# A transformer's second block: the first layer's feed-forward hidden columns in six parts in place of two

## The chip, the cores and the metric

The kernel runs on one core of one Trainium2 chip. The metric is the device time of one launch in microseconds, as the median of the runs shown; lower is better. Names of engines: TensorE (PE in the rows, PEld its weight loads), VectorE (DVE), ScalarE (ACT), GpSimd (POOL), and SyncE (SP), whose queue issues all the transfers spoken of here.

## The reference, cut to what matters

Two transformer blocks of two layers each follow each other, all in float32: 512 tokens of width 1024, and in the second block's first layer 256 context tokens beside them, 768 rows in all. The change touches the feed-forward of that layer:

```python
def conv_ffn_2(h, w_up, conv_w, conv_b, w_down):
    u = h @ w_up
    up = jnp.pad(u, ((0, 0), (1, 1), (0, 0)))
    u = up[:, :-2] * conv_w[0] + up[:, 1:-1] * conv_w[1] + up[:, 2:] * conv_w[2] + conv_b
    a, b = jnp.split(u, 2, axis=-1)
    return (jax.nn.silu(a) * b) @ w_down
...
    h = h + mx[5] * conv_ffn_2(modulate(rmsnorm_2(h, norm2_g[l]), mx[3], mx[4]), w_up[l], conv_w[l], conv_b[l], w_down[l])
    if need_ctx:
        hc = hc + mc[2] * (yc @ w_out[l])
        hc = hc + mc[5] * conv_ffn_2(modulate(rmsnorm_2(hc, norm2_g[l]), mc[3], mc[4]), w_up[l], conv_w[l], conv_b[l], w_down[l])
```

The hidden width is 2816, 22 chunks of 128. The up projection makes two column groups for each chunk, gate and value; a three-tap filter runs along the tokens; silu(gate) x value is the hidden chunk; the down projection sums over the 22 chunks.

## The kernel before

**Layout and precision.** Activations lie feature by token: X is [128, 8, 768]. Every float32 product is made of three fast ones: each operand is split into a high and a low part (HH and HL for the normalised rows, GH and GL for the hidden chunks, WH and WL for the weights), and a chunk of a tile is high x high, low x high, high x low. For 768 rows an accumulator is a pair of PSUM banks with 384 columns in each, so a chunk of a tile is six matmuls (`pe_chunk`, line 1428 for the matmul).

**Tiles and units.** A `Segment` is one projection; a `Tile` is 128 output columns of it; a `Unit` is one weight load, at most 1024 columns of a ring of four slots in this run (`ring` 4). An up tile has 8 chunks and one unit, a down tile of 11 chunks has two units of 6 and 5. The accumulators are three, PS0, PS1 and PS3, taken in turn by the tiles of all segments; `tile.after` is the tile whose emptying (`acc_free`) the first chunk waits for.

**The stage.** `ffn2(0)` lists four segments: up of half 0 (22 tiles, gate and value in turn), down of half 0 (8 tiles over 11 chunks), the same for half 1. The down result of each half is multiplied by a modulation column and added onto X (`gated_by`, line 2762, three VectorE instructions for each tile). `together` says how many tiles at a segment's start run in turn, chunk by chunk, in `tensor`: three for up of half 0, one for the other three segments. A down segment waits at each chunk for the hidden chunk (`g_lo`, at `seg.ready + k + 1`).

**What the other engines do for a tile.** On each engine the work stands in the order of the tiles. SyncE loads unit u when unit u - 4 is done (`load`, line 1204). ScalarE makes WH (`split_high`, line 1212) and VectorE WL (`split_low`, line 1223) of the unit that is 3 ahead, before they take the tile itself. For an up tile ScalarE then writes the own tap (line 1346), VectorE adds the two other taps (line 1393, six instructions) and so frees the accumulator; after a value tile ScalarE takes silu (line 1353), VectorE multiplies (line 1402), ScalarE writes GH (line 1355) and VectorE GL (line 1404).

**The end of the stage.** The last tile of the last down segment runs in two column halves (`pe_last`): 512 columns over all chunks, then 256. The squares of X for the next normalisation are taken by ScalarE (line 349) after each tile of that segment and summed by GpSimd (line 358). TensorE makes the means from them: `mean_sums` (line 370) ahead of the last chunk of the first half, `mean` (line 375) at chunk 5 of the second. The next stage begins when ScalarE's reciprocal root and VectorE's normalisation (lines 822 and 833) of its first chunk are done.

## Time and profile before

| | us |
|---|---|
| median of 3 runs | 2853.71 (2847.22 to 2855.23) |
| the profiled execution | 2852.95 |
| its span in the trace | 2851.2 |
| TensorE busy | 2782.6 (98% of the span) |
| VectorE busy | 1773.5 (62%) |
| ScalarE busy | 1144.9 (40%) |
| GpSimd busy | 174.0 (6%) |

The page's first part gives these shares. Its slices show TensorE at nine tenths or more in nearly all of 40 equal slices and its granted clock at nine tenths or more in all of them. TensorE's records overlap: a matmul of 384 columns is listed with 0.33 us while the next begins 0.17 us later, so the pace is read from starts and not from durations. The stage of the change lies between 1612 and 2171 us of the span.

### The profile page before, as it was taken

The page shows a single profiled execution, that of the slowest core. Times are in us where ns is not written, and L with a number is a line of the kernel's source. Part 1 is how long each engine was busy: PE and PEld are TensorE (multiplying, and loading weights), DVE is VectorE, ACT ScalarE, POOL GpSimd, SP SyncE. Part 2 cuts the span into 40 slices and gives each one's busy share as a digit, 9 for nine tenths or more (in the row PEclk, how much of TensorE's full clock was granted, in tenths as well). Part 3 has the DMA queues.
Part 4 walks back from the last instruction along what each step waited for, and adds up shares of the span by engine and source line. Part 5 has one row for each costly group of instructions (what it writes and reads, how often), then busy time and mean ns, then how long its engine had stood idle before and what let it go on. Part 6 is the DMA issues. An engine that isn't in the chain of part 4 may idle for free. (4 is left out here: it accounts for less than half of the span.)

```text
span 2851.2 us, 35933 instructions
## 1 busy us (share of the span) xinstructions
PE 2782.6 (98%) x14587; PEld 2363.3 (83%) x14587; DVE 1773.5 (62%) x2721; ACT 1144.9 (40%) x1762; POOL 174.0 (6%) x187
## 2 busy tenths in 40 slices
PE   9999999999899999999999999999999999999998
PEld 7658888888477888899956899999998975788887
DVE  6678867678768777576676565335534147674563
ACT  5255524443545434342265343223323236543342
POOL 0101000010210000010030100000010002100001
PEclk9999999999999999999999999999999999999999
DMA  5303243343122342236510121121122121232322
GB/s 210 111 16 126 92 149 114 93 137 121 42 97 83 106 144 96 89 119 216 206 48 32 58 74 65 56 72 67 55 62 70 66 94 52 74 111 81 112 85 85
DMA packets 85205, 269.96 MB, mean 95 GB/s; under 512 B 9264, under 2 KB 14256, under 8 KB 84656
## 3 DMA queue, kind: packets, MB, share of 16 engines
q1 hardware_dynamic: 85040, 267.66, 28.1%
q8 instruction: 116, 1.90, 0.3%
q14 instruction: 49, 0.40, 0.0%
HBM read 265.52 MB, written 2.10 MB: 94 GB/s over the span
## 5 line engine op out<-in xcount | busy, mean ns | idle before, releaser
L1428 PE MATMUL PS<-HH,WH 128*128 128x512 f32 (+2 forms) x3148 | 1037.4, 361 | 18.0 <-DVE HL L833 6.1
L1428 PE MATMUL PS<-HL,WH 128*128 128x512 f32 (+2 forms) x3148 | 1025.9, 357 | 0.0
L1428 PE MATMUL PS<-HH,WL 128*128 128x512 f32 (+2 forms) x3128 | 1019.2, 357 | 0.0
L1223 DVE TENSOR_TENSOR WL<-STAGE,WH 128x1024 fp32r<-128x1024 f32 (+2 forms) x418 | 480.2, 1151 | 454.3 <-ACT WH L1212 453.7
L1428 PEld LDWEIGHTS PS<-HH,WH 128*128 128x128 f32 x3148 | 583.8, 188 | 94.3 <-DVE HL L741 9.6
L1212 ACT ACTIVATE WH<-STAGE 128x1024 fp32r<-128x1024 f32 (+2 forms) x420 | 407.7, 973 | 617.6 <-DMA STAGE<-in_w_down 265.0
L1428 PEld LDWEIGHTS PS<-HL,WH 128*128 128x128 f32 x3148 | 584.1, 188 | 64.7 <-issue 2.4
L1428 PEld LDWEIGHTS PS<-HH,WL 128*128 128x128 f32 x3128 | 580.5, 188 | 62.4
L1428 PE MATMUL PS<-GH,WH 128*128 128x512 f32 (+2 forms) x913 | 304.1, 362 | 0.0
L1428 PE MATMUL PS<-GH,WL 128*128 128x512 f32 (+2 forms) x913 | 302.4, 360 | 0.0
L1428 PE MATMUL PS<-GL,WH 128*128 128x512 f32 (+2 forms) x913 | 302.3, 360 | 0.0
L1428 PEld LDWEIGHTS PS<-GL,WH 128*128 128x128 f32 x913 | 169.2, 188 | 20.2 <-issue 0.2
L1428 PEld LDWEIGHTS PS<-GH,WH 128*128 128x128 f32 x913 | 169.3, 188 | 20.1 <-issue 0.2
L1428 PEld LDWEIGHTS PS<-GH,WL 128*128 128x128 f32 x913 | 169.2, 188 | 19.8
L1393 DVE SCALAR_TENSOR_TENSOR CV<-PS,VEC,CV 128x255 f32<-128x255 f32 (+1 forms) x174 | 88.4, 549 | 97.2 <-ACT CV L1346 95.6
L1355 ACT ACTIVATE GH<-CV 128x512 fp32r<-128x512 f32 (+1 forms) x88 | 60.4, 686 | 190.2 <-DVE CV L1402 190.2
L292 DVE SCALAR_TENSOR_TENSOR PS<-MODBUF,COND 128x1024 f32<-128x1024 f32 x86 | 106.7, 1241 | 46.0 <-DMA MODBUF<-in_w_mod 42.5
L1393 DVE SCALAR_TENSOR_TENSOR CG<-PS,VEC,CG 128x127 f32<-128x127 f32 (+3 forms) x172 | 88.1, 553 | 51.2 <-ACT CG L1346 49.5
L1404 DVE TENSOR_TENSOR GL<-CV,GH 128x512 fp32r<-128x512 f32 (+1 forms) x88 | 66.8, 759 | 66.2 <-ACT GH L1355 66.2
L358 POOL TENSOR_TENSOR SQSUM<-SQ,SQ 128x512 f32<-128x512 f32 (+1 forms) x8 | 12.2, 1524 | 1515.5 <-ACT SQ L349 1515.5
L1379 DVE TENSOR_TENSOR U<-PS,RSTD 128x512 f32<-128x512 f32 x88 | 60.6, 689 | 67.2 <-PE PS L1428 59.5
L292 DVE SCALAR_TENSOR_TENSOR PS<-MODBUF,X 128x1024 f32<-128x1024 f32 x74 | 95.0, 1284 | 3.3
(243 smaller groups left out, 2444.2 us busy)
## 6 DMA issues: line engine op xcount, KB each, us to landing
STAGE<-in_w_up SPq DMA_DIRECT2D x176, 512.0 KB, 3.2
MODBUF<-in_w_mod SPq DMA_DIRECT2D x96, 512.0 KB, 4.1
STAGE<-in_w_in SPq DMA_DIRECT2D x84, 512.0 KB, 3.6
STAGE<-in_w_down SPq DMA_DIRECT2D x64, 384.0 KB, 3.1
STAGE<-in_w_down SPq DMA_DIRECT2D x64, 320.0 KB, 2.9
STAGE<-in_w_out SPq DMA_DIRECT2D x32, 512.0 KB, 4.7
BM<-in_na_bias SPq DMA_DIRECT2D x24, 256.0 KB, 2.5
CR<-in_const_ret SPq DMA_DIRECT2D x2, 1152.0 KB, 5.2
```

Of the source, the lines that this page charges most:

```text
L292: dve.scalar_tensor_tensor(out=PS[2][:].rearrange("p (c j) -> p c j", c=DC), in0=MODBUF[2 * self.l + buf][:], scalar=1.0, in1=cond, op0=AL ...
L358: pool.tensor_tensor(SQSUM[:, t0:t0 + tn], first[:, t0:t0 + tn], SQ[c % 2][:, t0:t0 + tn], ALU.add).then_inc(sq_added.sem, 1)
L1212: act.activation(WH[unit.slot][:, 0:size], STAGE[unit.slot][:, 0:size], ACT.Copy).then_inc(w_hi.sem, 1)
L1223: dve.tensor_tensor(WL[unit.slot][:, 0:size], STAGE[unit.slot][:, 0:size], WH[unit.slot][:, 0:size].bitcast(F32), ALU.subtract).then_inc(w ...
L1355: act.activation(seg.gh[:, t // 2, 0:n], CV[:, 0:n], ACT.Copy).then_inc(g_hi.sem, 1)
L1379: dve.tensor_tensor(U[s][:, 0:n], self.whole(tile), RSTD[:, 0:n], ALU.mult).then_inc(acc_free.sem, 1)
L1393: ins = dve.scalar_tensor_tensor(out=buf[:, a0 + shift:a0 + shift + an], in0=src[:, a0:a0 + an] if seg.late else self.acc(tile, col, an), ...
L1404: dve.tensor_tensor(seg.gl[:, t // 2, 0:n], CV[:, 0:n], seg.gh[:, t // 2, 0:n].bitcast(F32), ALU.subtract).then_inc(g_lo.sem, 1)
L1428: ins = pe.matmul(self.acc(tile, col, tn, p), w[:, c:c + P], r[:, k, t0:t0 + tn], start=(k == 0 and m == 0 and not (joined and p)), stop=( ...
```

## The change

The stage's hidden columns are taken in six parts of 2, 4, 4, 4, 4 and 4 chunks. `ffn2(0)` now lists twelve segments, up and down of each part, all with `together=3`; GH4 and GL4 hold four chunks in place of eleven. The down weights lie in memory as eight tiles of all 22 chunks and a part reads its columns of them (`k_at`), so a down unit is 256 KB (128 KB in the first part). The second layer's segments stay, with the same sizes read from the new layout. In `pe_last` the first mean stands ahead of the last chunk where there are fewer than six. The diff also brings classes and functions for another way to form the up products from pairs of tiles (`Turned`, `Pair`, `sevens_...`, a flag `sevens`); no segment sets that flag, so nothing of it is issued, and it is left out here.

```diff
@@ class Segment
-                         halved=0, paired=False):
+                         halved=0, paired=False, at=None, k_at=0, sevens=False):
...
+                self.at, self.k_at, self.sevens = half * n if at is None else at, k_at, sevens
...
@@ load
-                             seg.weights[seg.first + unit.tile.t][:, unit.k0 * P:unit.k1 * P]
+                             seg.weights[seg.first + unit.tile.t][:, (seg.k_at + unit.k0) * P:(seg.k_at + unit.k1) * P]
...
@@ pe_last
-                    if k == (1 if direct else 4 if seg.tokens == SEQ else 5):
+                    if k == min(seg.kc - 1, 1 if direct else 4 if seg.tokens == SEQ else 5):
...
@@ ffn2
+            if l == 0:
+                edges = [0, 2, 6, 10, 14, 18, 22]
+                for part, (c0, c1) in enumerate(zip(edges, edges[1:])):
+                    last = c1 == FF // P
+                    segments += [
+                        Segment(a["w_up2"], 2 * c0, 2 * (c1 - c0), DC, HH, HL, TOK, kind="hidden",
+                                at=2 * c0, gh=GH4, gl=GL4, own=1, others=((0, 1), (2, -1)), vec=VEC2[0], tap_col=V2_CW,
+                                bias_col=V2_CB, together=3, prep=None),
+                        Segment(a["w_down2"], 0, DC, c1 - c0, GH4, GL4, TOK, k_at=c0, ready=c0, out_dve=gated_by(0, 5, TOK),
+                                squares=(lambda t: X[:, t, 0:TOK]) if last else None, halved=int(last), together=3)]
+                return segments
             for half in range(2):
...
@@ lay_out
-        w_down.append(down_tiles(v["w_down_2"][l]))
+        w_down.append(v["w_down_2"][l].reshape(FF // P, P, DC, P).transpose(2, 1, 0, 3).reshape(DC, P, FF))
```

In what follows PS0, PS1, PS3 are the accumulators, WH0 to WH3 the slots of weights, and the number behind a name is the program's. On TensorE, where the first down segment begins, the program before goes on with the chunks of one tile:

```order
L1428 MATMUL PS3<-HL_51,WH1_67 128x384 x2
L1428 MATMUL PS3<-HH_50,WL1_61 128x384 x2
L1428 MATMUL PS0<-GH_109,WH2_68 128x384 x2
L1428 MATMUL PS0<-GL_110,WH2_68 128x384 x2
L1428 MATMUL PS0<-GH_109,WL2_62 128x384 x2
L1428 MATMUL PS0<-GH_109,WH2_68 128x384 x2
```

The changed program, where the second part's down segment begins:

```order
L1588 MATMUL PS3<-GH4_114,WL1_61 128x384 x2
L1588 MATMUL PS0<-GH4_114,WH2_68 128x384 x2
L1588 MATMUL PS0<-GL4_115,WH2_68 128x384 x2
L1588 MATMUL PS0<-GH4_114,WL2_62 128x384 x2
L1588 MATMUL PS1<-GH4_114,WH0_66 128x384 x2
L1588 MATMUL PS1<-GL4_115,WH0_66 128x384 x2
L1588 MATMUL PS1<-GH4_114,WL0_60 128x384 x2
L1588 MATMUL PS3<-GH4_114,WH1_67 128x384 x2
L1588 MATMUL PS3<-GL4_115,WH1_67 128x384 x2
L1588 MATMUL PS3<-GH4_114,WL1_61 128x384 x2
L1588 MATMUL PS0<-GH4_114,WH2_68 128x384 x2
```

The first down tile's second chunk, which came next, now stands behind the first chunks of the second and the third tile, and the third uses the accumulator of the up tile just ended.

On TensorE, around the first mean in the last tile's second column half, the program before has:

```order
L1428 MATMUL PS<-GH,WL_62 128x256
L375 MATMUL PS<-SQ_73,MEAN 128x512
L1428 MATMUL PS<-GH,WH_68 128x256
L1428 MATMUL PS<-GL,WH_68 128x256
L1428 MATMUL PS<-GH,WL_62 128x256
L1428 MATMUL PS<-GH,WH_69 128x256
L1428 MATMUL PS<-GL,WH_69 128x256
```

and in the changed program:

```order
L415 MATMUL PS<-SQ_73,MEAN 128x512
L1588 MATMUL PS<-GH_114,WH_69 128x256
L1588 MATMUL PS<-GL_115,WH_69 128x256
L1588 MATMUL PS<-GH_114,WL_63 128x256
L1588 MATMUL PS<-HH,WH_66 128x512
```

Behind the mean there stood six chunks of 256 columns (18 matmuls) before the next stage's first product on HH; now there is one.

On VectorE, where a down segment gives way to an up segment (WL is the low part of a unit, X the adding onto X), the program before has:

```order
L1223 TENSOR_TENSOR WL_63<-STAGE_57,WH_69 128x1024
L1223 TENSOR_TENSOR WL_60<-STAGE_54,WH_66 128x1024
L2762 SCALAR_TENSOR_TENSOR X<-PS,MOD_99,X 128x384
L2762 SCALAR_TENSOR_TENSOR X<-PS,MOD_99,X 128x128
L2762 SCALAR_TENSOR_TENSOR X<-PS,MOD_99,X 128x256
L1223 TENSOR_TENSOR WL_61<-STAGE_55,WH_67 128x1024
L1393 SCALAR_TENSOR_TENSOR CG<-PS,VEC_0_84,CG 128x384
```

and the changed program, at the first of the parts with four chunks:

```order
L1383 TENSOR_TENSOR WL_62<-STAGE_56,WH_68 128x1024
L3193 SCALAR_TENSOR_TENSOR X<-PS,MOD_99,X 128x384
L3193 SCALAR_TENSOR_TENSOR X<-PS,MOD_99,X 128x128
L3193 SCALAR_TENSOR_TENSOR X<-PS,MOD_99,X 128x256
L1383 TENSOR_TENSOR WL_63<-STAGE_57,WH_69 128x1024
L1553 SCALAR_TENSOR_TENSOR CG<-PS,VEC_0_84,CG 128x384
```

One unit of 1024 columns stands ahead of the adding of each tile in both; the up segment behind now begins with three tiles in turn, whose accumulators are these tiles'.

## Rows read from the trace of the kernel before

**Rows 1.** Table of stretches: the stage; us, busy time (instructions) of engines, granted clock, DMA.

```profile
1612.00:2171.20 559.20, 554.67 (x3184) 548.36 (x3182) 274.32 (x460) 170.73 (x198) 11.86 (x6) 1.00 0.20 63
```

**Rows 2.** TensorE's waits, 1560 to 2100: line, releaser, us in total, times, longest.

```profile
PE PS L1428 <- DVE CG L1393: 0.2, 1, 0.2
```

**Rows 3.** Timeline of TensorE: start, us, instruction; two ends of 116 rows.

```profile
1939.80 0.51 PE L1428 MATMUL PS<-HL,WH 128*128 128x384 f32 x2
...
1979.67 0.51 PE L1428 MATMUL PS<-HH,WL 128*128 128x384 f32 x2
```

**Rows 4.** Timeline, last up tile of half 0: start, us, instruction, idle before, releaser.

```profile
1801.14 0.51 PE L1428 MATMUL PS<-GH,WH 128*128 128x384 f32 x2
...
1801.40 0.99 ACT L1346 ACTIVATE CV<-PS,VEC 128x768 f32<-128x768 f32 x1 [4.47 <-PE PS L1428]
...
1802.42 2.56 DVE L1393 SCALAR_TENSOR_TENSOR CV<-PS,VEC,CV 128x384 f32<-128x384 f32 x6 [4.51 <-ACT CV L1346]
...
1806.96 0.96 DVE L1404 TENSOR_TENSOR GL<-CV,GH 128x768 fp32r<-128x768 f32 x1 [0.91 <-ACT GH L1355]
```

**Rows 5.** Timeline, a unit of the next up segment, and the adding behind it.

```profile
1876.21 0.33 SPq L1204 DMA_DIRECT2D STAGE<-in_w_up  x1
...
1879.41 1.06 ACT L1212 ACTIVATE WH<-STAGE 128x1024 fp32r<-128x1024 f32 x1 [5.71 <-DMA STAGE<-in_w_up]
...
1880.50 1.22 DVE L1223 TENSOR_TENSOR WL<-STAGE,WH 128x1024 fp32r<-128x1024 f32 x1 [5.95 <-ACT WH L1212]
1881.65 1.26 DVE L2762 SCALAR_TENSOR_TENSOR X<-PS,MOD,X 128x384 f32<-128x384 f32 x3
```

**Rows 6.** Transfers by kind: count, KB each, median us from issue to landing.

```profile
STAGE<-in_w_up SPq DMA_DIRECT2D x176, 512.0 KB, 3.2
...
BM<-in_na_bias SPq DMA_DIRECT2D x24, 256.0 KB, 2.5
```

**Rows 7.** Timeline, the fourth up tile's start behind the first one's taps.

```profile
1640.58 2.31 DVE L1393 SCALAR_TENSOR_TENSOR CG<-PS,VEC,CG 128x511 f32<-128x511 f32 x4 [6.18 <-ACT CG L1346]
...
1642.95 0.62 PE L1428 MATMUL PS<-HH,WH 128*128 128x384 f32 x2 [0.20 <-DVE CG L1393]
1643.40 0.51 PE L1428 MATMUL PS<-HL,WH 128*128 128x384 f32 x2
```

**Rows 8.** Timeline, the stage's end on TensorE, then GpSimd's sums.

```profile
2155.78 0.39 PE L1428 MATMUL PS<-GH,WH 128*128 128x512 f32 x1
...
2162.63 1.45 PE L370 MATMUL PS<-SQSUM,MEAN 128*128 128x512 f32 x4
...
2164.62 0.27 PE L1428 MATMUL PS<-GH,WH 128*128 128x256 f32 x1
...
2166.41 1.02 PE L375 MATMUL PS<-SQ,MEAN 128*128 128x512 f32 x2
...
2171.20 0.50 PE L1428 MATMUL PS<-HH,WH 128*128 128x512 f32 x1 [1.63 <-DVE HL L833]
...
2175.57 0.50 PE L1428 MATMUL PS<-HH,WH 128*128 128x512 f32 x1 [0.57 <-DVE HL L833]
...
2146.76 1.84 POOL L358 TENSOR_TENSOR SQSUM<-SQSUM,SQ 128x768 f32<-128x768 f32 x1 [9.60 <-ACT SQ L349]
2158.20 2.61 POOL L358 TENSOR_TENSOR SQSUM<-SQSUM,SQ 128x768 f32<-128x768 f32 x1 [9.60 <-ACT SQ L349]
```

**Rows 9.** Table of stretches, an idle and what follows: us, TensorE busy, granted clock, DMA.

```profile
1612.75:1619.20 6.45, 3.75 (x9) 0.74 0.24 81
843.96:850.90 6.94, 4.40 (x19) 0.77 0.23 77
1436.36:1442.10 5.74, 3.71 (x19) 1.00 0.14 46
2345.98:2351.70 5.72, 3.74 (x12) 0.81 0.14 46
2169.57:2174.95 5.38, 3.69 (x14) 1.00 0.48 161
```

More of the change, by code:

```diff
@@ L1168, in __init__ @@
                 u = ring
-                for tile in tiles:
+                for tile in order:
+                    if tile.seg.sevens:
+                        if tile is tile.seg.pairs[-1].value:
+                            m = tile.units[0].u
+                            tile.seg.pairs[-1].gate.splits, tile.splits = [m + 1, m + 2], [m + 3]
+                            u = m + 4
+                        continue
                     while u < len(self.units) and u - ring < tile.units[-1].u:
-                        tile.splits.append(u)
+                        if not self.units[u].tile.seg.sevens:
+                            tile.splits.append(u)
                         u += 1
@@ new lines, in sevens_high @@
+            def sevens_high(self, act, pair, what):
+                n, first, last = pair.n, slice(0, D // 2), slice(D // 2, D)
+                if what == "gate":
+                    self.split_high(act, pair.g.u)
+                elif what == "value":
+                    act.wait_ge(s_raw.sem, s_raw.at(4 * n + 2))
+                    self.split_high(act, pair.v.u)
+                elif what == "third":
+                    act.wait_ge(s_raw.sem, s_raw.at(4 * n + 1))
+                    act.activation(MH[:, last], MR[:, last], ACT.Copy).then_inc(s_hi.sem, 1)
+                elif what == "second":
+                    act.wait_ge(s_raw.sem, s_raw.at(4 * n + 3))
+                    act.activation(MH[:, first], MR[:, first], ACT.Copy).then_inc(s_hi.sem, 1)
+                elif what == "fourth":
+                    act.wait_ge(s_raw.sem, s_raw.at(4 * n + 4))
+                    act.activation(FH[:], FR[:], ACT.Copy).then_inc(s_hi.sem, 1)
@@ new lines, in sevens_dve @@
+            def sevens_dve(self, dve, seg):
+                pairs = seg.pairs
+                for i, pair in enumerate(pairs):
+                    past = pairs[i - 1] if i else None
+                    nxt = pairs[i + 1] if i + 1 < len(pairs) else None
+                    if past:
+                        self.sevens_out(dve, seg, past)
+                        self.sevens_gate(dve, seg, past)
+                    dve.wait_ge(taken.sem, taken.at(2 * pair.n + 1))
+                    dve.wait_ge(p_done.sem, p_done.at(5 * pair.n + 3))
+                    dve.tensor_tensor(UB[:], pair.rows[:, 0:SIDE], pair.b, ALU.add).then_inc(joined_up.sem, 1)
+                    if nxt:
+                        self.sevens_low(dve, nxt, "third")
+                    else:
+                        for u in pair.gate.splits:
+                            self.split_low(dve, u)
+                    self.sevens_join(dve, pair)
+                    if nxt:
+                        for what in ("gate", "second", "fourth", "value"):
+                            self.sevens_low(dve, nxt, what)
+                self.sevens_out(dve, seg, pairs[-1])
+                for u in pairs[-1].value.splits:
+                    self.split_low(dve, u)
+                self.sevens_gate(dve, seg, pairs[-1])
@@ L1532, in scalar @@
                                 self.act_splits(act, tile)
+                            if seg.leads and tile is tiles[-1]:
+                                for what in ("gate", "third", "value", "second", "fourth"):
+                                    self.sevens_high(act, seg.leads, what)
+                            if isinstance(seg.prep, Turned):
+                                seg.prep.act_ahead(act, tile)
                             self.act_out(act, tile)
@@ L1560, in vector @@
                                 self.dve_splits(dve, tile)
+                            if ahead:
+                                for what in ("second", "fourth", "value"):
+                                    self.sevens_low(dve, ahead, what)
                             if seg.prep:
```

339 lines of the change are left out of this document (334 added, 5 removed).

## The prediction

> **What bounds the kernel now.** I read the page first: TensorE is busy 98% of the span (table above), so the time is TensorE's own work plus what it waits. Then the table of stretches, for the stage that the change touches, the feed-forward of the second block's first layer: 559.20 us of which TensorE is busy 554.67, at full granted clock; VectorE is busy 274 us of it and ScalarE 171 [rows 1]. The list of TensorE's waits has 0.2 us, once, for this stage up to 2100 [rows 2]; beside it stands the stage's start, 2.70 us idle ahead of its first product (6.45 less 3.75 in the first of [rows 9]). So the stage is TensorE's work with nothing to win but tenths, and every wait that the new order makes is paid in full.
>
> The unit of the sums is the **chunk step**, one 128-row chunk of one tile: three products on two column parts, six matmuls of 384 columns. Between the first and the last row of [rows 3] lie 115 pairs of matmuls in 39.87 us, 0.1733 us for one matmul; a step is 1.04 us. An up tile (8 steps) is 8.32 us, a down tile of 11 chunks 11.44, of 4 chunks 4.16, of 2 chunks 2.08.
>
> **What stays.** The matmuls are the same products: 42 more of 384 columns and 21 fewer each of 512 and 256, since the last tile, which runs in column halves, has 4 chunks and not 11. A matmul of 512 columns takes 0.228 us (30 of them in 6.85), one of 256 0.119 (15 in 1.79) [rows 8]. 42 x 0.173 = 7.3 us against 21 x (0.228 + 0.119) = 7.3. TensorE's work changes by nothing, which excludes a gain from it.
>
> **What is added beside the path.** Every down tile is added onto X by VectorE in three instructions, 1.26 us together [rows 5]; 48 such groups in place of 16 are 40 us of VectorE. The down weights come and are split in 48 pieces and not 32. VectorE is idle half of the stage, so on average this has room. What counts is where it stands when TensorE asks for an accumulator: there are three, used in turn, so a tile can begin only when VectorE has emptied the tile three before it.
>
> **The hand-over.** The last up tile before a down segment ends when the first product on GH is issued, 1801.14. ScalarE's own-tap pass starts at 1801.40, VectorE's six tap passes at 1802.42 and take 2.56, so the accumulator is free at 1804.98; the low half of the hidden chunk starts at 1806.96 and takes 0.9 [rows 4]. After a release TensorE starts 0.06 us later (1640.58 + 2.31 = 1642.89 against 1642.95), and the first pair after a wait takes 0.45 us and not 0.35, so a wait costs 0.10 more [rows 7, 3]. The accumulator is usable 3.90 us after the tile's end, the last hidden chunk 6.76. Before, the down tiles ran one by one: the tile that takes this accumulator came 22.9 us later and the chunk was asked for 10.4 us later. That was the cover.
>
> **Up to down, parts of four chunks.** Three down tiles now run in turn, chunk by chunk. Two steps (2.08 us) come first; the third needs the accumulator of the up tile just finished: 3.90 - 2.08 + 0.10 = **1.92 us** of waiting. The last chunk is asked for at 5.04 + 6.24 = 11.3 us, past 6.76, so it is covered.
>
> **Inside up.** After three up tiles in turn the fourth needs the first one's accumulator, and the first ended only two steps before the third: again 3.90 - 2.08 + 0.10 = **1.92 us**. Before, one up segment began three wide, and there the third tile's second column pass covered all but the 0.2 of [rows 2]; the other began with one tile. VectorE's backlog behind it (two more emptyings, two splits of 1.15, one gating) ends about 13 us after the third tile, while the sixth up tile asks at 18.6: covered. Five parts, two such waits each: 10 x 1.92 = **19.2 us**.
>
> **Down to up.** VectorE splits a weight tile ahead of emptying each down tile, and that split waits for a load that is issued when the tile before is done. Issue 1876.21, landed and begun by ScalarE 1879.41, split 1880.50, emptying begun 1881.65, 1.26 long [rows 5]; the 3.2 of landing are the median of the 176 loads of this size [rows 6]. With about 0.2 us ahead of the issue (as from 1801.14 to 1801.40 for ScalarE) and 0.06 behind, the accumulator of the last down tile is free 6.96 us after the tile before it ended. In parts of four chunks the third up tile asks at 4.16 + 2.08 = 6.24: 0.72 + 0.10 = **0.82 us**, four times, **3.3 us**. With 11 chunks per tile it asked far later.
>
> **The first part, two chunks.** Up is four tiles, and VectorE's splits there have only 256 columns. The third tile's accumulator is free about 0.5 us after the segment ends, in time. The fourth's at 3.90, where the third down tile asks at 2.08: 1.92. Then the second chunk is asked for at 5.04 and is there at 6.76: 1.82 with the restart. Together 3.74. A load of 128 KB is in no row of this shape; 256 KB lands in 2.5 us and 512 KB in 3.2 [rows 6], so 1.8 to 2.5, and I take 2.2, on the line through both. Its split lies between nothing and the 1.15 of 1024 columns [rows 5]; I take 0.45, by the columns and a fixed part. Then the fifth down tile waits for the second one's accumulator: 0.2 + 2.2, two splits, emptying and release are 4.6 us since the first tile's end, asked at 4.16, 0.5 with the restart. At the end of the part three loads of 512 KB, three splits of 1.15 and three emptyings follow each other while a tile takes only 2.08 us: the three first up tiles find their accumulators late by 0.8, 1.5 and 1.4, 3.6 us together (2 to 5, with the landing). Part one: 3.74 + 0.5 + 3.6 = **7.8 us**.
>
> **The end of the stage.** From the first matmul of the last tile to the first of the next stage pass 2171.20 - 2155.78 = 15.42 us [rows 8], and 33 x (0.228 + 0.119) = 11.5 of them are products. Now there are 4 chunks, 4.2 us; the other 7.3 move ahead of that point. The chain that ends there does not shorten with them. GpSimd's last sum of squares begins 2.42 after that first matmul and takes 2.61, where the one before took 1.84, so the sum is there at 4.3 to 5.1. Before, TensorE asked for it at 6.85 (2162.63); now after 9 x 0.228 = 2.05: it waits 2.2 to 3.0 us. The first column pass then ends 1.99 later (2162.63 to 2164.62), at 6.3 to 7.1, and from there to the next stage it is 6.58 us as before, bound by the last squares, the reciprocal root and the normalisation. So 12.9 to 13.7 in place of 15.42, with 7.3 moved out: +4.8 to +5.6. A weight split that stood inside VectorE's normalisation before is done earlier, which takes away the 0.57 wait of [rows 8] with its restart: net **+4.5**.
>
> **Clock.** With an idle of 2.70 us the granted clock was 0.74 over that idle and the 3.75 us behind it, so 0.26 x 6.45 = 1.7 us were lost on top; with 2.54 it was 0.77 over 6.94, 1.6 lost; with 1.98 and 2.03 us once 0.81 and once 1.00; with 1.69 it stayed 1.00 [rows 9]. Full is 2.4 GHz, the low level 1.2. The ten waits would show as idles of about 1.66 (the one that shows as 0.20 in [rows 7] cost 0.46), nearest to the one that kept its clock: I count none. The two idles at the end, 2.2 to 3.0 and about 3.7, I count as fallen: 0.8, as most of the first lies under other waits, and 1.7. End: **7.0**. The Trainium skill ("TensorE: Matmul & The Clock Gate", section "What's actually happening") says that half rate is the default and comes back after an idle window; read strictly, none of these waits but the last would lower the clock, and the sum would be some 1 to 2 lower. The 2.54 us of [rows 9], after which the clock did fall, speak against reading it so.
>
> **Sum.** 19.2 + 3.3 + 7.8 + 7.0 = 37.3 us on the profiled run's 2852.95 is 2890.3. That run lies 0.8 under the median; I predict **2891 us**, 1.3% slower.
>
> **Rivals.**
> 1. The clock falls at the ten waits too, at half of them or at all: +8.5 to +17, and in part one: 2899 to 2911. For it: one idle near 2 us lost 0.19 of its stretch. Chance 0.20.
> 2. No fall at all, 2.5 less: 2888. Against it the rows at 2.54 and 2.70. Chance 0.13. This is near what the Trainium skill's clock page gives.
> 3. The hand-overs are shorter than in the rows, or overlap more: 2862 to 2879. The place is VectorE's tap passes, 2.56 us at each of the ten waits. Chance 0.10.
> 4. VectorE becomes the bound in the narrow parts: load, both splits and emptying take some 5.2 us per down tile against 4.16. If they ran one behind the other it would cost 1.05 x 5 x 5 = 26 more, 2917. Against it: three accumulators give 12.5 us, and the loads overlap. Chance 0.05.
> 5. Not slower: were an accumulator handed on within 2.08 us, the price of the ten waits would be nothing, and with the end covered the time would be 2852. It decides at 3.90 against 2.08, and no row is that short. That the change is not what it says belongs here: it brings code for a scheme of seven products per pair, which would take work off TensorE, but the order of instructions holds the same products as before. Chance 0.04, of which 0.01 faster.
> The forecast, a fall at the end only, 2880 to 2898: 0.48.
>
> **Range.** 2879 to 2912 takes in the forecast, rivals 1 and 2 and the bounds of the loads. About 0.3% (8.6 us) is what a measurement can tell from no change: faster 0.01, same 0.03, slower 0.96.
>
> **What would show it.** In the new profile TensorE's waits in the stage should be: ten of some 1.7 us on the tap passes (CG and CV), four of under 1 us on the adding onto X, a group around the first part, one of 2 to 3 us on the GpSimd sum and a larger one on the normalisation. Matmul counts must stay. It is wrong if the ten waits are absent or over 3 us, if TensorE waits for weights, or if the granted clock over the stage is under 0.97.

## The result, and the profile after

The changed kernel takes 2899.97 us (median of 4 runs, 2896.88 to 2900.5), the kernel before beside it 2853.07: a ratio of 1.0165, with an interval of 1.0148 to 1.0183. It is slower by 46.9 us, where 37 were forecast. The profiled execution is the one at 2900.5, with a span of 2898.8.

The page's first part, of the changed kernel (engines' busy us, share, instructions): VectorE has 40 us more, as worked out for 48 addings in place of 16; TensorE has as many matmuls as before (14587), and its share fell from 98% to 96%.

```profile
PE 2795.9 (96%) x14587; PEld 2368.0 (82%) x14587; DVE 1813.7 (63%) x2833; ACT 1146.7 (40%) x1778; POOL 173.4 (6%) x187
```

The list of TensorE's waits from 1600 to 2230 (line, releaser, us in total, times, longest) stood at 0.2 us in the feed-forward before [rows 2]. L1588 is the matmul that was L1428, L1553 the tap passes, L3193 the adding onto X, L1564 the low half of a hidden chunk, L410 and L415 the two kinds of mean, L398 GpSimd's sum of squares, L873 a stage's normalisation:

```profile
PE PS L1588 <- DVE CV L1553: 10.0, 6, 1.7
PE PS L1588 <- DVE CG L1553: 8.5, 6, 1.7
PE PS L410 <- POOL SQSUM L398: 8.2, 1, 8.2
PE PS L1588 <- DVE HL L873: 6.1, 2, 3.4
PE PS L1588 <- DVE X L3193: 5.2, 7, 1.0
PE PS L1588 <- DVE GL L1564: 1.6, 1, 1.6
PE PS L415 <- ACT SQ L389: 0.4, 1, 0.4
```

The order of the list is the result in short. CV (ten us, the third down tile's accumulator) and CG (the fourth up tile's) are the ten hand-overs, one more CV in part one and the old 0.2 of CG; X is down to up and part one; the HL line is 2.71 us ahead of this stage and 3.41 ahead of the next; the third line, 8.2 us once, is the surprise, since 2.2 to 3.0 were forecast.

From the stage's first product to the next stage's first product passed 555.75 us before (1615.45 to 2171.20) and pass 599.85 now (1619.62 to 2219.47): 44.1 us arise in this stretch, of 47.6 between the spans of the two profiled executions. In the span the changed kernel comes to the stage 4.2 us later than the kernel before; the program ahead of it is the same, and over all the profiled kernels below that point lies between 1614.2 and 1619.6, so this is scatter of the executions.

The places, in TensorE's timeline of the changed kernel (start, us, instruction, idle before, releaser). First one hand-over of each kind in the second part, with the X wait behind it:

```profile
1707.07 0.62 PE L1588 MATMUL PS<-HH,WH 128*128 128x384 f32 x2 [1.66 <-DVE CG L1553]
...
1752.71 0.62 PE L1588 MATMUL PS<-GH,WH 128*128 128x384 f32 x2 [1.66 <-DVE CV L1553]
...
1786.92 0.62 PE L1588 MATMUL PS<-HH,WH 128*128 128x384 f32 x2 [0.65 <-DVE X L3193]
```

The ten are all 1.66 or 1.67, the four X waits behind the parts of four chunks 0.59 to 0.72. The CG rows of the five parts lie at 1707.07 and, four parts later, at 2125.80: 104.68 us a part. Its 96 chunk steps at 1.0401 are 99.85, so a part loses 4.83 us in its three waits; 1.92 + 1.92 + 0.82 = 4.66 were forecast. The table of stretches (us, TensorE, its weight loads, VectorE, ScalarE, GpSimd busy; then granted clock, DMA) shows that TensorE kept its full clock, 2.4 GHz, at such waits. The first two rows are the second part's CG and CV waits with what follows, the third is part one:

```profile
1705.40:1711.00 5.60, 3.94 (x23) 3.94 (x23) 4.86 (x11) 2.67 (x3) 0.00 (x0) 1.00 0.63 234
1750.00:1757.00 7.00, 5.34 (x32) 5.02 (x31) 5.05 (x9) 2.15 (x4) 0.00 (x0) 1.00 0.13 38
1660.00:1666.50 6.50, 5.71 (x19) 5.71 (x20) 3.27 (x8) 0.46 (x2) 0.00 (x0) 0.53 0.14 38
```

Part one in the timeline:

```profile
1657.86 0.62 PE L1588 MATMUL PS<-GH,WH 128*128 128x384 f32 x2 [1.66 <-DVE CV L1553]
...
1660.79 1.01 PE L1588 MATMUL PS<-GH,WH 128*128 128x384 f32 x2 [1.61 <-DVE GL L1564]
1661.59 0.84 PE L1588 MATMUL PS<-GL,WH 128*128 128x384 f32 x2
```

Pairs start 0.35 us apart at full clock. After the second wait they start 0.64 apart: the clock fell to its lower level, 1.2 GHz, which it did not after the first wait. And the end of the stage on TensorE, the rows that answer to the first five of [rows 8], where the wait for the sum did not exist:

```profile
2198.84 0.50 PE L1588 MATMUL PS<-GH,WH 128*128 128x512 f32 x1
...
2209.40 2.93 PE L410 MATMUL PS<-SQSUM,MEAN 128*128 128x512 f32 x4 [8.23 <-POOL SQSUM L398]
...
2214.57 1.13 PE L415 MATMUL PS<-SQ,MEAN 128*128 128x512 f32 x2 [0.44 <-ACT SQ L389]
...
2219.47 0.80 PE L1588 MATMUL PS<-HH,WH 128*128 128x512 f32 x1 [3.41 <-DVE HL L873]
```

The last tile begins at 2198.84 and asks for GpSimd's sum 2.3 us later (2.05 forecast); the sum comes 10.5 us after that beginning, where 4.3 to 5.1 were forecast. Why it comes so late is read backwards through the other engines. GpSimd, then VectorE, of the last down segment:

```profile
2186.16 1.84 POOL L398 TENSOR_TENSOR SQSUM<-SQ,SQ 128x768 f32<-128x768 f32 x1 [575.62 <-ACT SQ L389]
...
2204.80 4.55 POOL L398 TENSOR_TENSOR SQSUM<-SQSUM,SQ 128x768 f32<-128x768 f32 x2 [3.21 <-ACT SQ L389]
```

```profile
2180.07 1.27 DVE L3193 SCALAR_TENSOR_TENSOR X<-PS,MOD,X 128x384 f32<-128x384 f32 x3 [5.17 <-PE PS L1588]
2183.34 0.69 DVE L1383 TENSOR_TENSOR WL<-STAGE,WH 128x512 fp32r<-128x512 f32 x1 [2.00 <-ACT WH L1372]
2183.95 1.26 DVE L3193 SCALAR_TENSOR_TENSOR X<-PS,MOD,X 128x384 f32<-128x384 f32 x3
2186.64 1.92 DVE L1383 TENSOR_TENSOR WL<-STAGE,WH 128x512 fp32r<-128x512 f32 x1 [1.43 <-ACT WH L1372]
2188.48 1.25 DVE L3193 SCALAR_TENSOR_TENSOR X<-PS,MOD,X 128x384 f32<-128x384 f32 x3
...
2193.01 1.26 DVE L3193 SCALAR_TENSOR_TENSOR X<-PS,MOD,X 128x384 f32<-128x384 f32 x3
...
2202.59 2.43 DVE L3193 SCALAR_TENSOR_TENSOR X<-PS,MOD,X 128x384 f32<-128x384 f32 x6
```

GpSimd was idle before each sum (3.21 us before the last two): it waited for ScalarE's squares. ScalarE (L389 the squares, L1372 the high half of a weight) waited some 3.2 us for VectorE's adding before each square from the third on, as here:

```profile
2185.99 0.61 ACT L1372 ACTIVATE WH<-STAGE 128x512 fp32r<-128x512 f32 x1
2189.76 0.85 ACT L389 ACTIVATE SQ<-X 128x768 f32<-128x768 f32 x1 [3.16 <-DVE X L3193]
```

And VectorE, though TensorE had finished the tiles long before, waited 1.43 us for ScalarE's high half before each of the low halves that took 1.92. That is a ring: adding of one tile, its squares, the next weight's high half behind them on ScalarE, its low half on VectorE, and only then the next adding. One turn is 4.53 us (2188.48 to 2193.01). It has a second part that no row of before had: the low half of 512 columns takes 0.69 us in the first rows and 1.92 from the moment that GpSimd's sums begin.

### The profile page after: what moved, and what is told of

It is laid out like the page before. It is cut to its first block and busy times, and to the rows that moved or that the text cites. A ratio compares the mean times of both kernels' runs of the same rounds, so it can differ in the third digit from the quotient of the medians.

```text
span 2898.8 us, 36107 instructions
## 1 busy us (share of the span) xinstructions
PE 2795.9 (96%) x14587; PEld 2368.0 (82%) x14587; DVE 1813.7 (63%) x2833; ACT 1146.7 (40%) x1778; POOL 173.4 (6%) x187
## 5 line engine op out<-in xcount | busy, mean ns | idle before, releaser
L1588 PE MATMUL PS<-HH,WH 128*128 128x512 f32 (+2 forms) x3148 | 1038.6, 362 | 31.4 <-DVE CG L1553 8.5
L1588 PE MATMUL PS<-HL,WH 128*128 128x512 f32 (+2 forms) x3148 | 1025.9, 357 | 0.0
L1588 PE MATMUL PS<-HH,WL 128*128 128x512 f32 (+2 forms) x3128 | 1019.3, 357 | 0.0
L1383 DVE TENSOR_TENSOR WL<-STAGE,WH 128x1024 fp32r<-128x1024 f32 (+4 forms) x434 | 486.7, 1123 | 397.7 <-ACT WH L1372 397.4
L1588 PEld LDWEIGHTS PS<-HH,WH 128*128 128x128 f32 x3148 | 583.0, 188 | 110.5 <-DVE CG L1553 10.3
L1372 ACT ACTIVATE WH<-STAGE 128x1024 fp32r<-128x1024 f32 (+4 forms) x436 | 410.7, 944 | 597.8 <-DMA STAGE<-in_w_down 240.4
L1588 PEld LDWEIGHTS PS<-HL,WH 128*128 128x128 f32 x3148 | 584.4, 188 | 64.6 <-issue 2.4
L1588 PEld LDWEIGHTS PS<-HH,WL 128*128 128x128 f32 x3128 | 580.5, 188 | 62.4
L1588 PE MATMUL PS<-GH,WH 128*128 128x512 f32 (+2 forms) x913 | 305.2, 365 | 11.7 <-DVE CV L1553 10.0
L1588 PE MATMUL PS<-GL,WH 128*128 128x512 f32 (+2 forms) x913 | 302.2, 361 | 0.0
L1588 PE MATMUL PS<-GH,WL 128*128 128x512 f32 (+2 forms) x913 | 302.0, 361 | 0.0
L1588 PEld LDWEIGHTS PS<-GH,WH 128*128 128x128 f32 x913 | 169.6, 189 | 34.2 <-DVE CV L1553 11.9
L1588 PEld LDWEIGHTS PS<-GL,WH 128*128 128x128 f32 x913 | 170.1, 189 | 20.0 <-issue 0.2
L1588 PEld LDWEIGHTS PS<-GH,WL 128*128 128x128 f32 x913 | 169.9, 189 | 19.5
L1553 DVE SCALAR_TENSOR_TENSOR CG<-PS,VEC,CG 128x127 f32<-128x127 f32 (+3 forms) x172 | 88.1, 553 | 125.5 <-ACT CG L1506 123.9
L3193 DVE SCALAR_TENSOR_TENSOR X<-PS,MOD,X 128x128 f32<-128x128 f32 (+3 forms) x192 | 88.8, 509 | 70.8 <-PE PS L1588 70.6
L1553 DVE SCALAR_TENSOR_TENSOR CV<-PS,VEC,CV 128x255 f32<-128x255 f32 (+1 forms) x174 | 88.3, 549 | 66.9 <-ACT CV L1506 65.4
L1564 DVE TENSOR_TENSOR GL<-CV,GH 128x512 fp32r<-128x512 f32 (+1 forms) x88 | 66.8, 759 | 66.2 <-ACT GH L1515 66.2
L398 POOL TENSOR_TENSOR SQSUM<-SQ,SQ 128x512 f32<-128x512 f32 (+1 forms) x8 | 12.2, 1523 | 1595.0 <-ACT SQ L389 1595.0
```

The lines of the kernel that those rows point to most:

```text
L398: pool.tensor_tensor(SQSUM[:, t0:t0 + tn], first[:, t0:t0 + tn], SQ[c % 2][:, t0:t0 + tn], ALU.add).then_inc(sq_added.sem, 1)
L1372: act.activation(WH[unit.slot][:, 0:size], STAGE[unit.slot][:, 0:size], ACT.Copy).then_inc(w_hi.sem, 1)
L1383: dve.tensor_tensor(WL[unit.slot][:, 0:size], STAGE[unit.slot][:, 0:size], WH[unit.slot][:, 0:size].bitcast(F32), ALU.subtract).then_inc(w ...
L1553: ins = dve.scalar_tensor_tensor(out=buf[:, a0 + shift:a0 + shift + an], in0=src[:, a0:a0 + an] if seg.late else self.acc(tile, col, an), ...
L1564: dve.tensor_tensor(seg.gl[:, t // 2, 0:n], CV[:, 0:n], seg.gh[:, t // 2, 0:n].bitcast(F32), ALU.subtract).then_inc(g_lo.sem, 1)
L1588: ins = pe.matmul(self.acc(tile, col, tn, p), w[:, c:c + P], r[:, k, t0:t0 + tn], start=(k == 0 and m == 0 and not (joined and p)), stop=( ...
```

## The experiments

The edits are against the changed kernel; "the stage" is the time from its first product to the next stage's first one, 599.85 us in the changed kernel and 555.75 in the kernel before. The theory at the outset: hand-overs at 1.92 us each, as forecast, and the ring at the end, found in the trace after. Rivals: the price goes by the number of down units and addings; the end is GpSimd's own length.

Stage times hold one thing that the edits do not touch: between the stage's first product and the fourth up tile pass 25.9 us where the clock stays up and 27.3 to 27.5 where it falls at the stage's start. It fell in the kernel before, with GpSimd's sums cut, with three and with four parts and with the three edits together, and not in the changed kernel and the other runs.

**Up segments one tile at a time** from the second part on.

```diff
-                                bias_col=V2_CB, together=3, prep=None),
+                                bias_col=V2_CB, together=1 if part else 3, prep=None),
```

> The six parts, but from the second part on an up segment begins with one tile and not three in turn. Hand-over theory: the five waits of 1.66 us on the CG taps go (1.92 us each by the sum), and the accumulator waits on X at the start of up go too, since the second up tile asks a whole tile (8.3 us) later: about 3.7 for four parts and some 2.8 of the first part's. 9.6 + 3.7 + 2.8 = 16 us less: 2884. The five waits on the CV taps stay at 1.66. Rival (the waits are VectorE's backlog and only move): the time stays at 2895 to 2900 and the CV waits grow by what the CG waits lose.

Measured 2878.47 us, a ratio of 1.0103 (1.0086 to 1.0119); the stage is 584.28, 15.6 less where 16 were expected. Its waits:

```profile
PE PS L1588 <- DVE CV L1553: 10.0, 6, 1.7
PE PS L410 <- POOL SQSUM L398: 8.2, 1, 8.2
...
PE PS L1588 <- DVE X L3193: 0.5, 1, 0.5
PE PS L1588 <- DVE CG L1553: 0.2, 1, 0.2
```

The five CG waits and six of the seven X waits are gone, CV and the end are untouched. The hand-over into the fourth up tile and that from down to up come from the three tiles that run in turn, and cost together what they had been reckoned at. The rival of a price by units falls, since the units and addings are unchanged, and so does that of waits which only move, since the CV waits did not grow.

**Down segments one tile at a time.**

```diff
-                                squares=(lambda t: X[:, t, 0:TOK]) if last else None, halved=int(last), together=3)]
+                                squares=(lambda t: X[:, t, 0:TOK]) if last else None, halved=int(last), together=1)]
```

> The six parts, but every down segment begins with one tile, as in the kernel before. Hand-over theory: the third tile's wait of 1.66 goes, but the last hidden chunk is asked for after three steps (3.12 us) and is there at 6.76, so a wait of 3.7 us on GL takes its place in five parts, shown as an idle of about 3.5, and the granted clock falls behind each (1.7 us): +3.5 each, and +2 in the first part: 2919. Rival (three in turn are the cost, one by one is free as it was with eleven chunks): the five waits go and nothing comes, 2890.

Measured 2917.39 (one run); the stage is 616.95, 17.1 more. The CV waits become longer ones on the hidden chunk, and, what had not been expected, the wait for the sum shrinks:

```profile
PE PS L1588 <- DVE GL L1564: 23.4, 6, 5.6
...
PE PS L410 <- POOL SQSUM L398: 2.7, 1, 2.7
```

Here is one row of the five waits, with the next pair:

```profile
2192.57 1.01 PE L1588 MATMUL PS<-GH,WH 128*128 128x384 f32 x2 [3.55 <-DVE GL L1564]
2193.37 0.84 PE L1588 MATMUL PS<-GL,WH 128*128 128x384 f32 x2
```

A wait of 3.55 us is paid, and the clock fell behind all five, as expected: in four with the first pair, as here, and at the second part's only 0.9 us after the work had begun again (from 1758.35 on pairs start 0.64 us apart). So three down tiles in turn are the cheaper choice at the hidden chunk, though they make a wait of their own.

**The ring cut**: in the last down segment ScalarE makes the next weight's high half ahead of a tile's squares.

```diff
-                            if not tile.ends:
+                            ahead = bool(seg.squares) and seg.kc == 4
+                            if not tile.ends and not (ahead and 1 <= t <= 5):
                                 self.act_splits(act, tile)
+                            if ahead and t < 5:
+                                self.act_splits(act, tiles[t + 1])
```

> The six parts; in the last down segment ScalarE makes the high part of the next weight unit before it squares the rows of the tile, for tiles 1 to 5. Ring theory (adding on VectorE, squares on ScalarE, weight split on ScalarE behind them, weight split on VectorE, next adding: 4.53 us a tile against TensorE's 4.16): the ring is cut, VectorE keeps up, and TensorE's wait for the GpSimd sum falls from 8.2 to 2.2 to 3.0 us: 5 to 6 us less, 2894. Rival (the VectorE split beside a GpSimd sum is slow, 1.92 in place of 0.69, and that alone is the cause): the wait stays near 8, 2900.

Measured 2887.47, a ratio of 1.0133 (1.0118 to 1.0148); the stage is 591.68, 8.2 less. VectorE's addings in it, and the sum on TensorE:

```profile
2185.44 1.26 DVE L3196 SCALAR_TENSOR_TENSOR X<-PS,MOD,X 128x384 f32<-128x384 f32 x3
2186.62 1.76 DVE L1383 TENSOR_TENSOR WL<-STAGE,WH 128x512 fp32r<-128x512 f32 x1
2188.30 1.25 DVE L3196 SCALAR_TENSOR_TENSOR X<-PS,MOD,X 128x384 f32<-128x384 f32 x3
```

```profile
2199.17 1.56 PE L410 MATMUL PS<-SQSUM,MEAN 128*128 128x512 f32 x4 [2.07 <-POOL SQSUM L398]
```

These two addings follow each other in 2.86 us and not 4.53, and the wait is 2.07, near the 2.2 to 3.0 of the prediction. GpSimd's sums are no shorter here (1.84 us and more), so their own length is not the cause, and the split beside them is still slow (1.76), so it alone is not the cause either. The means took 1.56 us and not 2.93: behind a wait of 2.07 the clock did not fall.

**GpSimd's sums cut to 32 of 768 columns.** The other columns are left out, so the means behind this stage are not the right ones.

```diff
+                        if self.seg.kc == 4:
+                            tn = 32
                         pool.tensor_tensor(SQSUM[:, t0:t0 + tn]
```

> The six parts; GpSimd's sums of squares in the last down segment cover 32 columns and not 768, so that means and what follows are not the reference's: a look at the cost of GpSimd beside VectorE. If GpSimd's sum is what makes a VectorE split of 512 columns take 1.92 us, the splits take 0.69 there, the ring shrinks to about 3.5 us a tile, VectorE keeps up and the wait for the sum is 0.3 to 1 us: 7 to 8 less, 2892. If the split is slow for another reason, it stays at 1.92, the ring at 4.5, and the wait falls only by the last sums themselves, to 4 or 5 us: 2896.

Measured 2886.45 (one run), where 2892 was expected; the stage is 591.01, 8.8 less. The wait for the sum is 1.81 us, more than the 0.3 to 1 expected. The wait, then VectorE (the kernel's lines stand two further down here, so that L412 is L410):

```profile
2197.04 1.56 PE L412 MATMUL PS<-SQSUM,MEAN 128*128 128x512 f32 x4 [1.81 <-POOL SQSUM L400]
```

```profile
2184.97 1.26 DVE L3195 SCALAR_TENSOR_TENSOR X<-PS,MOD,X 128x384 f32<-128x384 f32 x3
2187.66 0.69 DVE L1385 TENSOR_TENSOR WL<-STAGE,WH 128x512 fp32r<-128x512 f32 x1 [1.43 <-ACT WH L1374]
2188.27 1.26 DVE L3195 SCALAR_TENSOR_TENSOR X<-PS,MOD,X 128x384 f32<-128x384 f32 x3
```

The same ring, with ScalarE's squares and split in it, turns in 3.30 us, and the low half is 0.69 again. The 1.92 is what the split takes beside GpSimd's sum. This is in line with the Trainium skill ("SBUF — State Buffer", section "Who interferes with whom"), which says that a VectorE instruction with two inputs in SBUF contends with a GpSimd instruction that reads SBUF; the split reads two. The addings, with one input in SBUF and one in PSUM, kept their length beside GpSimd: in the run before this one that at 2188.30 took 1.25 us in the middle of two sums:

```profile
2185.98 4.10 POOL L398 TENSOR_TENSOR SQSUM<-SQSUM,SQ 128x768 f32<-128x768 f32 x2 [1.02 <-ACT SQ L389]
```

This run also shows part one with the clock up, behind the same two waits of 1.66 and 1.61, and there the fifth down tile's wait appears that had been forecast with 0.5:

```profile
1657.31 0.61 PE L1590 MATMUL PS<-GH,WH 128*128 128x384 f32 x2 [1.61 <-DVE GL L1566]
...
1663.43 0.61 PE L1590 MATMUL PS<-GH,WH 128*128 128x384 f32 x2 [0.62 <-DVE X L3195]
```

**Three parts** of 8, 7 and 7 chunks, and **four parts** of 6, 6, 5 and 5 (GH and GL in place of GH4 and GL4).

```diff
-                edges = [0, 2, 6, 10, 14, 18, 22]
+                edges = [0, 8, 15, 22]
```
```diff
-                edges = [0, 2, 6, 10, 14, 18, 22]
+                edges = [0, 6, 12, 17, 22]
```

> The stage in three parts of 8, 7 and 7 chunks, nothing else changed. Theory (a price of 1.92 us for each hand-over between segments, the end apart): two hand-overs into the fourth up tile and three into the third down tile, 5 x 1.92 = 9.6 us; no wait on the adding onto X, since the third up tile asks at 7.3 + 2.08 = 9.4 us, past 6.96; at the end the squares of a tile have 7.3 us, so VectorE keeps up, TensorE asks for GpSimd's sum 18 x 0.228 = 4.1 us after the last tile's first matmul and finds it at 4.3 to 5.1, 12.9 to 13.7 to the next stage in place of 15.42 with 12 x 0.347 = 4.2 moved ahead: about +2. Sum +11.6 over the kernel before: 2865 us. Rival (the price goes by the number of down units and addings, 24 groups in place of 16 where the six parts have 48): a third to a quarter of the six parts' 44.1, 11 to 13, and TensorE's waits not at the hand-overs; here only the places tell the two apart.

> The stage in four parts of 6, 6, 5 and 5 chunks, nothing else changed. Theory: three hand-overs into the fourth up tile and four into the third down tile, 7 x 1.92 = 13.4 us; none on X (asked at 5.2 + 2.08 = 7.3, past 6.96); at the end VectorE's and ScalarE's ring of 4.53 us is shorter than a tile's 5.2, so the backlog of the six parts is gone and TensorE waits for GpSimd's sum 1.6 to 2.4 us (asked 12 x 0.228 = 2.7 after the last tile's first matmul, there at 4.3 to 5.1) and not 8.2: +3.7 to +4.5, and some 1 for the clock. Sum about +18 to +19: 2871 us. Rival (by down units and addings, 32 groups): half of 44.1, +22, 2875. If the wait for the sum is still over 4 us, the ring is not what made it.

Three parts: 2862.21 us, a ratio of 1.0034 (1.0021 to 1.0048), the stage 567.06, which is 11.3 above before where 11.6 was expected. Five waits of 1.66 at the hand-overs, none on X, none for the sum. The list of its waits, whose CG line has the 0.2 of [rows 2] in it:

```profile
PE PS L1588 <- DVE CV L1553: 5.0, 3, 1.7
PE PS L1588 <- DVE CG L1553: 3.5, 3, 1.7
```

The price goes by the hand-overs and by where they lie. Four parts: 2875.08, a ratio of 1.0074 (1.0059 to 1.0089), the stage 578.86, 23.1 above before where 18 to 19 were expected. The seven waits are there with 1.66, but the wait for the sum is 4.80 us and not 1.6 to 2.4:

```profile
2184.51 2.93 PE L410 MATMUL PS<-SQSUM,MEAN 128*128 128x512 f32 x4 [4.80 <-POOL SQSUM L398]
```

By the sign that the expectation had set, the ring was not what made the wait. That holds for the ring as it was meant there, a turn slower than a tile: a turn took 4.66 us here (from 2163.31 to 2167.97), less than a tile's 5.2. The theory was mended, behind this result, by counting from the segment's start. Three tiles that run in turn end within 2.1 us of each other. The first one's adding is in time, the third one's begins two turns later: in the changed kernel at 2188.48, where its tile ended at 2181.95, so 6.5 us late. That backlog is there from the start, and it drains only by a tile's time less a turn: not at all with tiles of 4.16 us, by half a us with 5.2. It accounts for the short sums as well: their turn of 3.30 us was shorter than a tile, and still the sixth adding began 3.7 us behind its tile (2192.54 against 2188.83), with the wait of 1.81.

**Two down tiles in turn** tests this, since one turn less is behind.

```diff
-                                squares=(lambda t: X[:, t, 0:TOK]) if last else None, halved=int(last), together=3)]
+                                squares=(lambda t: X[:, t, 0:TOK]) if last else None, halved=int(last), together=2)]
```

> Six parts, every down segment begins with two tiles in turn and not three. Theory for the hand-over: the last hidden chunk is asked for after 6 steps, 6.24 us, and is there at 6.76: a wait of 0.52 + 0.10 in place of 1.92 at five of the segments, -6.5 us; part one asks for its second chunk at 2.08 and waits 4.7 in place of 3.7, +1. Theory for the end, as the four parts left it (the tiles that run in turn end within 2.1 us, and the ring of adding, squares and two splits takes them on only every 4.5 us, so a backlog of some 6.5 us stands there from the start and drains only by a tile's time less 4.5): with two tiles in turn one ring less is behind, so TensorE waits for GpSimd's sum about 4 to 5.5 us and not 8.2, some -3. Together 2891 to 2892. Rival for the end (the ring is slower than a tile, 4.53 against 4.16, and the wait is what that adds up to over the segment): the wait stays at 7.5 us or more, 2895.

Measured 2889.69, a ratio of 1.0136 (1.0121 to 1.0151); the stage is 592.97, 6.9 less. One hand-over and the sum:

```profile
1754.12 0.61 PE L1588 MATMUL PS<-GH,WH 128*128 128x384 f32 x2 [0.44 <-DVE GL L1564]
...
2198.10 2.50 PE L410 MATMUL PS<-SQSUM,MEAN 128*128 128x512 f32 x3 [5.45 <-POOL SQSUM L398]
```

Both as expected: 0.44 for 0.52, and 5.45 in 4 to 5.5. In part one there is one wait of 4.59 in place of two.

**Five parts** of 4, 4, 4, 4 and 6 chunks, with none of two chunks.

```diff
-                edges = [0, 2, 6, 10, 14, 18, 22]
+                edges = [0, 4, 8, 12, 16, 22]
```

> Five parts of 4, 4, 4, 4 and 6 chunks: no part of two chunks, and six at the end. Theory: nine hand-overs at 1.92 us, 17.3; four waits on the adding onto X of 0.66 + 0.26, 3.7; at the end the backlog of three tiles drains by 6.24 - 4.6 us a tile and is nearly gone at the seventh, so TensorE waits for the sum 1 to 2 us, +3.5 to +4.5. Sum +25, 2878 us. In the first part there is one wait of 1.66 and no fall of the clock, so the part of two chunks is what cost 9.6. Rival (the first part is dear because it is the first, whatever its size): waits of 5 us or more there, and 2884.

Measured 2874.88 (one run), the stage 578.01, 22.3 above before. The first part has one wait of 1.66 at full clock, the X waits are 0.54 to 0.69, the wait for the sum is 0.74 (1 to 2 expected):

```profile
2184.68 1.56 PE L410 MATMUL PS<-SQSUM,MEAN 128*128 128x512 f32 x4 [0.74 <-POOL SQSUM L398]
```

The part of two chunks is dear for its size and not for being first. Over the kernels that keep the ring, the wait for the sum follows the backlog at the sixth tile. (Its tile's end is the last tile's first matmul less one tile; the adding's start is VectorE's row.)

| kernel | a tile, us | in turn | adding behind the tile's end, us | wait for the sum, us |
|---|---|---|---|---|
| six parts | 4.16 | 3 | 2202.59 - 2194.68 = 7.9 | 8.23 |
| six, two in turn | 4.16 | 2 | 2191.29 - 2186.25 = 5.0 | 5.45 |
| six, one by one | 4.16 | 1 | 2219.50 - 2217.25 = 2.3 | 2.71 |
| four parts | 5.20 | 3 | 2177.70 - 2171.58 = 6.1 | 4.80 |
| five parts | 6.24 | 3 | 2177.74 - 2174.10 = 3.6 | 0.74 |
| three parts | 7.28 | 3 | 2162.47 - 2160.99 = 1.5 | none |

With tiles of one length the wait follows the backlog one to one. With longer ones TensorE asks later: 6.5 us behind the sixth tile's end with tiles of 4.16, 8.1 with 5.20 and 9.8 with 6.24, which takes off the rest.

**Two edits and three edits together**: up one at a time and the ring cut; then two down tiles in turn as well.

```diff
-                                bias_col=V2_CB, together=3, prep=None),
+                                bias_col=V2_CB, together=1 if part else 3, prep=None),
...
+                            if ahead and t < 5:
+                                self.act_splits(act, tiles[t + 1])
...
-                                squares=(lambda t: X[:, t, 0:TOK]) if last else None, halved=int(last), together=3)]
+                                squares=(lambda t: X[:, t, 0:TOK]) if last else None, halved=int(last), together=2)]
```

(The last edit is in the second of the two kernels alone.)

> Six parts, with both earlier edits: up segments from the second part on begin one tile at a time, and in the last down segment ScalarE splits the next tile's weights ahead of a tile's squares. Theory (the two costs are independent): 15.6 + 8.2 us less than the six parts, 2876 us; left are the five waits on CV of 1.66, the first part, and a wait for GpSimd's sum of about 2. Rival (the waits at the end feed on the same delays as those at the hand-overs, so that one edit takes what the other would): 2882 or more.

> Six parts with three edits: up segments one tile at a time from the second part on, down segments two in turn, the next weights split ahead of the squares at the end. Theory: left are five waits of about 0.6 us at the hidden chunk, part one with some 10, and at the end a wait for the sum of 2 us or less: 2873.7 - 5 x 1.3 + 1 = 2868 us, still slower than the kernel before. Rival (a two-wide start makes new waits, as it leaves VectorE one accumulator less in hand): no gain over 2874.

Measured 2873.66 (ratio 1.0068, 1.0051 to 1.0085) and 2869.66 (1.0064, 1.0047 to 1.0081); the stages are 575.86 and 572.16, that is 24.0 and 27.7 below the six parts. The first is the sum of its two edits, 15.6 + 8.2, so the costs are independent. The second keeps five waits of 0.44 and part one. By their ratios to the kernel before as it ran beside each, the two can't be told apart (1.0068 and 1.0064); in the traces they differ by 3.7 us, and there the second's clock fell at the stage's start, which cost 1.55 us (27.44 against 25.89). Without that it would be 5.2 under the first, where 5.5 were expected. Of the kernels tried, none is under the kernel before: each cut adds hand-overs, and none takes a product from TensorE.

## Why the prediction was right, and where it was not

The sign and the bound were right: TensorE's work did not change, and each wait was paid in full. The time lies in the range, but 2 us above the forecast's own 2880 to 2898 and at the foot of rival 1's 2899 to 2911. The range reached up there for a fall of the clock at the ten waits, which did not come; what filled it was the end of the stage, so that the time was met is in part luck. By its terms, each measured as the time between two rows less the chunk steps that lie between them:

| term of the sum | predicted, us | measured, us |
|---|---|---|
| ten hand-overs and four X waits | 19.2 + 3.3 | 23.2 |
| part one | 7.8 | 9.7 |
| the last tiles, up to the next stage's first product | 4.5 + 0.7 + 0.8 | 12.9 |
| behind that product | 1.7 - 0.7 | -0.7 |
| the stage's start (clock) | 0 | -1.6 |
| ahead of the stage | 0 | 4.2 |

(In the third and fourth rows the 0.57 wait with its restart, 0.7, which lay behind that product and which the forecast of the end took off, is set apart.) The last two rows are scatter as far as the runs show: the granted clock was 0.94 in the stretch from the stage's first product to the fourth up tile before and 1.00 in the changed kernel. Behind the next stage's first product the clock fell, as forecast (that matmul took 0.80 us, and 0.50 before); where the 1.7 us by which that row is below its forecast were gained is not shown.

**The ten waits.** Right in number, place and size: 1.66 and 1.67 where 1.66 was forecast, worked out from a tile that had been covered by 22.9 us before. The up segment one tile at a time took away its share and nothing else. That the clock would stay up at them was right as well: 1.00 around them. Rivals 1 and 3 fall here.

**Down to up.** 0.59 to 0.72 shown, 0.72 forecast; and they vanish in parts of 7 or 8 chunks and 5 or 6, as the 6.96 against the third tile's asking time said.

**Part one.** The waits are those forecast, 1.66 and 1.61, and 0.57, 0.99 and 0.97 at the three first up tiles (3.3 us with 0.26 added to each, as from 1.66 to 1.92; 3.6 forecast). The step that failed is the clock: it was counted as staying up there, and it fell after the second wait, which took some 2.5 us: the nine pairs from 1660.79 on took 5.68 us, and at full clock they take 0.45 + 8 x 0.347 = 3.23. The half us of the fifth down tile does not show, since TensorE at half speed asked later; where the clock stayed up, with GpSimd's sums cut, it did.

**The end is the term that was mis-sized**, by 6.9 us, of 10.3 between the 37.3 forecast and the 47.6 of the two profiled executions. The step was: "GpSimd's last sum of squares begins 2.42 after that first matmul and takes 2.61 ... so the sum is there at 4.3 to 5.1". These are durations from a kernel whose tiles took 11.4 us, and where GpSimd was idle for 9.60 us ahead of its sum [rows 8]. With tiles of 4.16, three of them ending together, neither VectorE nor ScalarE is there in time, and the sum came at 10.5. The prediction did hold VectorE's load, both splits and emptying against the tile, as rival 4, and found 5.2 us against 4.16. It set this aside with three accumulators and overlapping loads, and it did not look at the last segment, where ScalarE's squares stand in the chain of each tile's split, and where a third engine reads beside VectorE. What showed it were the ring cut, two tiles in turn, and four parts, whose miss mended the account: not only a turn of 4.53 against 4.16, but two turns of backlog from three tiles that end together. The slow turn takes both the chain through ScalarE and the slow split beside GpSimd: cutting either left a wait of some 2 us.

The clock at the end was forecast as fallen and fell: the means took 2.93 us against 1.45 before. After the shorter wait of 2.07 in the run with the ring cut it did not, so that 8.2 us went with 6.2 of wait; 1.4 of the rest is the means' length, 2.93 against 1.56. The clock's prices were taken from one trace, and such a row can come out either way: the 2.70 us ahead of the stage's first product, after which 0.74 was granted [rows 9], came again as 2.71 in the changed kernel, and there the clock stayed up.

**Not slower** had 0.04: a hand-over shows 1.66 with six, five, four and three parts, and even three are 0.34% slower.

## What to carry to other kernels

When work is cut finer, the engine whose share stays the same still pays at each seam: take for every accumulator the time from a tile's end to its release and hold it against the time until the next asking, and do so for the first and the last segment apart. Where several tiles run in turn, they also end together: count the turns of the ring behind them, across the engines, from the first of them on, and do not take idle engines' durations from a kernel that gave them nearly three times the time. A step that two engines hand back and forth (adding, squares, split) has a turn longer than either engine's busy time shows.

## What the runs showed of the hardware that was not expected

VectorE's split of 512 columns takes 0.69 us alone and 1.92 beside a GpSimd sum of 1.84, and 0.69 again where the sum is cut to 32 columns (0.25 us).

TensorE's clock fell after two idles of 1.66 and 1.61 us with 1.3 us of work between them, in the changed kernel and at the same place in three of its variants (in one the second idle was 1.59); in a fourth (GpSimd's sums cut) the same two idles left it up. At none of the ten single idles of 1.66 did it fall. Behind the wait for the sum it stayed up with 2.07 and fell with 2.71; after 3.55 it fell in five of five. The same idle can end either way: ahead of the stage's first product all twelve kernels have 2.70 or 2.71 us, and the clock fell in five of them and stayed up in seven. Here is the stretch from that product to the fourth up tile, with the granted clock last but two, in the changed kernel and in the kernel before:

```profile
1619.62:1645.52 25.90, 25.70 (x146) 22.59 (x147) 20.10 (x36) 12.84 (x22) 0.00 (x0) 1.00 0.04 11
1615.45:1642.95 27.50, 27.30 (x147) 23.76 (x147) 20.04 (x35) 11.62 (x20) 0.00 (x0) 0.94 0.09 31
```

Ahead of the next stage's first product ten of the kernels have an idle of 3.41 or 3.42; the clock fell behind it in nine, in four of these only when work had gone on for 1 to 1.5 us, and with up segments one tile at a time it stayed at 1.00. The Trainium skill ("TensorE: Matmul & The Clock Gate", section "Why this matters for your kernels") gives one length of idle between bursts of matmuls that is not to be passed. No one length parts these rows, with falls behind 1.66 and 1.61 and none behind a 3.41, so here the rows decide.
